# Second norm applied as a token scale behind the up projection, two gelu chunks ahead of the pooling chunks, gate biases loaded in four pieces

## The chip, the cores and the metric

One Trainium2 chip, eight cores, one launch. Each core computes 64 of the 512 tokens (and the tokens before them that it needs) and reads all the weights itself from HBM; the cores exchange nothing. The time is that of the slowest core, in device microseconds. The kernel before takes 1147.41 us, the median of two runs (1146.93 and 1147.88). Each core has TensorE (PE), with its weight loads as a row of their own (PEld), VectorE (DVE), ScalarE (ACT), GpSimd (POOL), and SyncE (SP), which issues the DMAs here.

## What is computed

The reference is one layer of a streaming encoder. Cut to its core (`D = 2048`, `D_FF = 5632`, everything float32):

```
h = rms_norm(x, norm_mix_g) * (1 + sc1) + sh1
z = h @ w_in + b_in                       # x_rnn, g_rnn, x_pool, g_br
ya = rg_lru(conv4(x_rnn)) * gelu(g_rnn)
yb = multiscale_pool(x_pool)              # window means of 2, 4, 8, 16
merged = sigmoid(ga) * (ya @ proj_a) + sigmoid(gb) * (yb @ proj_b)
x = x + gt1 * (merged @ w_out)

h = rms_norm(x, norm_ffn_g) * (1 + sc2) + sh2
up = causal_dwconv(h @ w_up, ffn_conv_w, ffn_conv_b)   # 3 taps
x = x + gt2 * ((silu(up_act) * up_lin) @ w_down)
out = rms_norm(x, final_g)
```

`sh1, sc1, gt1, sh2, sc2, gt2` come from `silu(c) @ ada_w + ada_b`, a product of 2048 by 12288. `rms_norm` divides a token by the root of its mean square: a factor for each token, the same for all channels.

## The kernel before, in words

**Weights.** All weights stream through SBUF in units of 128 x 2048 float32 (1 MB; the weights of a LRU head are half a unit). `stream()` lists them in one order: adaLN blocks mixed with the recurrent branch's `x` and `g` units, then the chunks of `chunks()`. SP issues one load for each unit in that order (line 489). A unit goes into one of nine slots in the late part, and SP waits in order until PE is done with the unit that lay in the slot before, so that the loads follow PE's releases.

**Two halves of a weight.** A float32 product is made of three faster ones. ACT copies a unit rounded into `w_hi` (line 851, one of four buffers), DVE subtracts to get `w_lo` in the place of the unit (line 1147), and PE multiplies low, high and high again with the high and low halves of the tokens (`three`, lines 580 to 582). The stationary operand is the token tile (66 tokens), the moving one 512 weight columns; twelve matmuls make a unit. PE waits for `w_lo` of the unit. The `dn` units (down projection, line 729) and the adaLN units (line 605) are used as plain float32, with no split.

**Chunks.** Behind the LRU heads PE works on chunks of four units, each giving 66 tokens by 512 channels: `gr` (gelu branch), `xp` (pooling branch, 82 tokens), `gb`, `ga`, `pb`, `pa`, `wo`, then eleven groups of `ua`, `ul` and `dn`. A chunk's result is tokens by channels; ACT evicts it to `rows` (`rows_out`, line 951), PE turns it with four transposes against an identity (`turn`, line 748) in the middle of the next chunk, and ACT or DVE goes on from there with channels on partitions (`after_turn`, `later`). Each engine runs a program written out by hand, in the order of the loops `for c ... for k ...` at the end of each engine's block.

**Second norm.** For each of the four `wo` chunks DVE makes the new residual `x2` (line 1317) and `h2f = x2 * gain2` (line 1321), ACT squares `x2` into `sq` (line 986), and PE adds the squares over channels with a matrix of ones, so that each of 128 partitions holds all 66 sums (line 756). Ahead of chunk `("ua", 0)` all engines run a special sequence: PE turns `wo` 3 and adds its squares; DVE makes the variance (line 1350), ACT the root (line 1007), DVE the reciprocal (line 1352); then for each quarter of the channels DVE multiplies by it and adds the shift (lines 1363, 1364), ACT rounds to `h2_hi` (line 1012) and DVE makes `h2_lo` (line 1372). The first product of `ua` 0 waits for the first quarter of `h2_lo`. The eviction of `ua` and `ul` multiplies each token by 0 or 1 (`ROW_AT`), which blanks the tokens before the start of the sequence, as the causal convolution needs.

**Around the first chunks.** The chunk order is `gr` 0, `xp` 0, `xp` 1, `gr` 1, `gr` 2, `gr` 3. In the chunk behind `gr` 0 the last LRU head (number 7) is finished: `lru_decay` and `lru_square` on ACT, `lru_input`, `lru_var`, `lru_rooted`, `lru_scan` on DVE. POOL makes the windows of a `xp` chunk (lines 522 to 535), and ACT waits for them two chunks later, ahead of a weight copy. Behind the load of ("gr", 1, 0) SP issues two transfers of short rows: `x_own` (line 502, 264 bytes a row) and all gate biases (line 503, 1 KB a row). The two lie in columns of `h_lo` that are free by then.

## Time and profile before

| | |
|---|---|
| time, median of two runs | 1147.41 us |
| the profiled execution's own time | 1148.52 us |
| its span, core 6, the slowest | 1146.7 us |
| spans of the eight cores | 1123.6 to 1146.7 us |
| PE busy | 1015.7 us (89%) |
| DVE busy | 798.1 us (70%) |
| ACT busy | 593.4 us (52%) |
| bytes moved, mean rate | 369.37 MB, 322 GB/s |

How to read it: a busy share is an average over stages that have different limits. The profile's fifth table names the engine and line that ended each idle time; the windows give, for a stretch, the busy time of each engine with the number of its instructions, the mean clock granted to PE (1.00 is 2.4 GHz, 0.50 is 1.2 GHz), the share of time in which the sixteen DMA engines were busy, and the rate. Engine rows in brackets are idle time before the row and what ended it.

### The profile page before, as it was taken

To read this page: it belongs to the slowest core of one execution; us is meant where nothing else is said; L and a number is where in the kernel's file an instruction comes from. 1 tells how busy PE (TensorE), PEld (TensorE's weight loads), DVE (VectorE), ACT (ScalarE), POOL (GpSimd) and SP (SyncE) were. 2 spreads that over 40 slices of the span, in tenths; PEclk is the share of its full clock that TensorE was granted. 3 is DMA by queue.
4 is the path that set the end of the run, shared out by engine and by line. 5 is a ranking of instruction groups with operands and counts; after the bars stand their busy time and mean duration, and the time that the engine had idled before them with its cause. 6 is when DMAs were issued, how large, how long until landed. Compare 5 with 4: busy or idle time off the path is not lost.

```text
span 1146.7 us, 11013 instructions; the slowest of 8 cores (1123.6 to 1146.7 us)
## 1 busy us (share of the span) xinstructions
PE 1015.7 (89%) x4336; PEld 602.9 (53%) x4336; DVE 798.1 (70%) x737; ACT 593.4 (52%) x541; POOL 28.2 (2%) x37
## 2 busy tenths in 40 slices
PE   4559689999999758899999999699999889898997
PEld 1116467777777525465555555455554444443454
DVE  2554488798879847678888877687676566756572
ACT  2140435656455647558667656575455344544452
POOL 0000000000000000700000000000000000000000
PEclk9759789999999788879899899889999899899989
DMA  9999999999999979989999999879999999999995
GB/s 290 340 341 338 343 320 302 305 344 314 319 333 311 312 259 307 336 297 303 337 343 331 342 345 339 306 240 343 346 333 346 342 337 343 345 340 341 341 339 190
DMA packets 55166, 369.37 MB, mean 322 GB/s; under 512 B 7851, under 2 KB 9803, under 8 KB 11083
## 3 DMA queue, kind: packets, MB, share of 16 engines
q1 hardware_dynamic: 55115, 368.67, 95.3%
q8 instruction: 34, 0.56, 0.2%
q14 instruction: 17, 0.14, 0.0%
HBM read 368.12 MB, written 0.52 MB: 321 GB/s over the span
## 4 chain that ended last, share of the span: by engine, by line
PE 63%; DMA 22%; DVE 6%; ACT 4%; issue 2%; SPq 1%; POOL 1%; DVEq 0%; ACTq 0%
PE ps L580 13%; PE ps L582 13%; PE ps L581 13%; DMA raw<-ada_w 12%; DMA raw<-w_ua 7%; PE ps L586 6%; PE ps L588 6%; PE ps L587 5%; DVE w_lo L1147 3%; PE ps L729 2%; PE ps L605 2%; ACT w_hi L851 2%; DMA raw<-w_ul 2%; DMA raw<-w_dn 2%; SPq L489 1%
## 5 line engine op out<-in xcount | busy, mean ns | idle before, releaser
L1147 DVE TENSOR_TENSOR w_lo<-raw,w_hi 128x2048 fp32r<-128x2048 f32 (+1 forms) x209 | 466.2, 2253 | 104.8 <-ACT w_hi L851 104.4
L851 ACT ACTIVATE w_hi<-raw 128x2048 fp32r<-128x2048 f32 (+1 forms) x209 | 389.3, 1879 | 158.6 <-DMA raw<-w_ua 57.2
L582 PE MATMUL ps<-w_lo,h_hi 128*66 128x512 f32 (+1 forms) x704 | 297.2, 422 | 0.0
L581 PE MATMUL ps<-w_hi,h_hi 128*66 128x512 f32 (+1 forms) x704 | 296.9, 422 | 0.0
L580 PE MATMUL ps<-w_hi,h_hi 128*66 128x512 f32 x480 | 201.8, 420 | 36.0 <-DVE w_lo L1147 30.6
L1161 DVE SCALAR_TENSOR_TENSOR acc<-raw,cact,acc 128x1024 f32<-128x1024 f32 x92 | 118.1, 1283 | 61.5 <-DMA raw<-ada_w 59.7
L582 PEld LDWEIGHTS ps<-w_lo,h_hi 128*66 128x66 f32 (+1 forms) x704 | 105.5, 150 | 73.4 <-issue 8.4
L581 PEld LDWEIGHTS ps<-w_hi,h_hi 128*66 128x66 f32 (+1 forms) x704 | 105.8, 150 | 66.7 <-issue 7.1
L580 PE MATMUL ps<-w_hi,h_lo 128*66 128x512 f32 (+1 forms) x224 | 98.2, 438 | 26.7 <-DVE w_lo L1147 26.7
L580 PEld LDWEIGHTS ps<-w_hi,h_hi 128*66 128x66 f32 x480 | 70.5, 147 | 95.8 <-DVE w_lo L1147 45.3
L586 PE MATMUL ps<-h_hi,w_lo 128*128 128x512 f32 x256 | 106.9, 417 | 7.8 <-DVE h_lo L1140 4.8
L587 PE MATMUL ps<-h_hi,w_hi 128*128 128x512 f32 x256 | 103.7, 405 | 0.0
L588 PE MATMUL ps<-h_lo,w_hi 128*128 128x512 f32 x256 | 103.6, 405 | 0.0
L729 PE MATMUL ps<-raw,uf 128*64 128x512 f32 x352 | 81.1, 601 | 0.9 <-DMA raw<-w_dn 0.9
L605 PE MATMUL ps<-raw,cact 128*32 128x512 f32 x352 | 54.8, 711 | 27.4 <-DMA raw<-ada_w 24.8
L586 PEld LDWEIGHTS ps<-h_hi,w_lo 128*128 128x128 f32 x256 | 50.6, 198 | 33.9 <-issue 13.9
L580 PEld LDWEIGHTS ps<-w_hi,h_lo 128*66 128x66 f32 (+1 forms) x224 | 34.9, 156 | 53.7 <-DVE w_lo L1147 29.5
L588 PEld LDWEIGHTS ps<-h_lo,w_hi 128*128 128x128 f32 x256 | 50.7, 198 | 11.0
L587 PEld LDWEIGHTS ps<-h_hi,w_hi 128*128 128x128 f32 x256 | 50.9, 199 | 9.7
L857 ACT ACTIVATE sums<-ps 128x512 f32<-128x512 f32 x12 | 7.2, 599 | 92.5 <-PE ps L613 92.5
L1285 DVE TENSOR_TENSOR conv_l<-ps,par_ffn 128x256 f32<-128x256 f32 x11 | 4.7, 425 | 61.1 <-PE ps L748 61.1
L729 PEld LDWEIGHTS ps<-raw,uf 128*64 128x64 f32 x352 | 23.2, 137 | 44.7 <-issue 40.6
(150 smaller groups left out, 811.6 us busy)
## 6 DMA issues: line engine op xcount, KB each, us to landing
raw<-ada_w SPq DMA_DIRECT2D x96, 1024.0 KB, 18.4
raw<-w_ua SPq DMA_DIRECT2D x44, 1024.0 KB, 18.0
raw<-w_ul SPq DMA_DIRECT2D x44, 1024.0 KB, 19.1
raw<-w_dn SPq DMA_DIRECT2D x43, 1024.0 KB, 19.4
raw<-w_x SPq DMA_DIRECT2D x16, 1024.0 KB, 17.4
raw<-w_gr SPq DMA_DIRECT2D x16, 1024.0 KB, 15.3
raw<-w_gb SPq DMA_DIRECT2D x16, 1024.0 KB, 9.8
raw<-w_ga SPq DMA_DIRECT2D x16, 1024.0 KB, 9.3
```

Of the source, the lines that this page charges most:

```text
L489: sp.dma_start(raw[:, slot, half], w_of[key[0]][key[1], key[2], :, half]).then_inc(loaded(key, j)[0], 16)
L580: pe.matmul(out, a_lo, b_hi, start=start, stop=False)
L581: pe.matmul(out, a_hi, b_hi, start=False, stop=False)
L582: return pe.matmul(out, a_hi, b_lo, start=False, stop=stop)
L586: pe.matmul(out, w_l, b_hi, start=start, stop=False)
L587: pe.matmul(out, w_h, b_hi, start=False, stop=False)
L588: return pe.matmul(out, w_h, b_lo, start=False, stop=stop)
L605: mm = pe.matmul(ps[j * TILE:(j + 1) * TILE, ada_bank(i)], small["cact"][:, t:t + 1].broadcast_to([P, TILE]), w[:, j * MC:(j + 1) * MC], s ...
L729: mm = pe.matmul(ps[half, DOWN_BANK + n], uf[:, g % 2, t], down_weights(key, t), start=g == 0 and t < 2, stop=g == GROUPS - 1 and t >= QT - 2)
L851: act.activation(hi, full, ACT.Copy).then_inc(hi_made, 1)
L1147: v.tensor_tensor(lo, full, hi.bitcast(F32), ALU.subtract).then_inc(lo_made, 1)
L1161: v.scalar_tensor_tensor(s, w, c, s, ALU.mult, ALU.add).then_inc(mac, 1)
```

## The change

The norm's factor of a token is the same for all channels, and so is what the matrix product makes of it: `(r * (x2 * gain2) + sh2) @ W` is `r * ((x2 * gain2) @ W) + sh2 @ W`. The changed kernel gives PE the unscaled `x2 * gain2` for 66 tokens and `sh2` as a 67th token, multiplies the 66 rows of the result by `r` and the 67th by 1 when ACT evicts them, and adds the 67th row to the others in the turn: the turn is now a float32 matmul with a constant matrix of 67 rows by 66 columns (an identity, and a last row of 0 or 1 for each token) in place of a transpose. The blanking of tokens is part of the factor and of that last row.

With it: `h2_hi` and `h2_lo` of a quarter are made behind each `wo` chunk. The sums of squares are made as one column of 66 partitions. The special sequence ahead of ("ua", 0) is gone; the turn of `wo` 3 stands behind the first unit of ("ua", 0), its sum of squares behind the third, and the factor is made in the first unit of ("ul", 0). Of the other changes, the chunk order is `gr` 0, `gr` 1, `xp` 0, `xp` 1, `gr` 2, `gr` 3; three operations of the last LRU head stand a unit later on DVE and `keep_rec` two units later on ACT; `x_own` is loaded behind ("gr", 2, 0), and the gate biases in four pieces behind ("gr", 3, 0), ("gr", 3, 2), ("gb", 0, 1) and ("gb", 0, 3). At the end the last turn stands ahead of the sums of squares.

```diff
-    c = [("gr", 0), ("xp", 0), ("xp", 1), ("gr", 1), ("gr", 2), ("gr", 3)]
+    c = [("gr", 0), ("gr", 1), ("xp", 0), ("xp", 1), ("gr", 2), ("gr", 3)]
...
+                    if chunk[0] in ("ua", "ul"):
+                        mm = pe.matmul(ps[:, turn_bank(chunk), t * m:(t + 1) * m], rows[0:SHIFTED, i % 2, t * P:(t + 1) * P],
+                                       const[0:SHIFTED, TURN_AT:TURN_AT + EXT], start=True, stop=True)
+                        continue
...
-                if chunk == ("ua", 0):
-                    turn(before)
-                    square_sums(NQ - 1, EXT, sq2_made, sum2)
...
-                    if k == (0 if c == len(CH) - 2 else 1) and before in turn_at and chunk != ("ua", 0):
+                    if k == (0 if c == len(CH) - 2 or chunk == ("ua", 0) else 1) and before in turn_at:
                         turn(before)
-                    if k == 3 and before[0] == "wo" and chunk[0] == "wo":
-                        square_sums(before[1], EXT, sq2_made, sum2)
+                    if k == (2 if chunk == ("ua", 0) else 3) and before[0] == "wo":
+                        token_sums(before[1])
...
-                scale = const[0:m, ROW_AT:ROW_AT + 1] if name in ("ua", "ul") else 1.0
+                scale = 1.0
+                if name in ("ua", "ul"):
+                    m, scale = SHIFTED, token[0:SHIFTED]
+                    act.wait_ge(token_ready, 1)
...
+            def token_scale():
+                v.wait_ge(sum2, NQ)
+                v.wait_ge(token_set, 1)
+                v.tensor_scalar(token[0:EXT], ps[0:EXT, SUM_BANK, 0:1], 1.0 / D, EPS, ALU.mult, ALU.add).then_inc(var2, 1)
+                v.wait_ge(std2, 1)
+                step(v.reciprocal(token[0:EXT], token[0:EXT]))
+                v.tensor_tensor(token[0:EXT], token[0:EXT], const[0:EXT, ROW_AT:ROW_AT + 1], ALU.mult).then_inc(token_ready, 1)
...
-                    if c == 2 and k == 0:
+                    if c == 2 and k == 1:
                         lru_rooted(HEADS - 1)
                         lru_scan(HEADS - 1)
```

DVE's program around the second norm, before, from the residual of `wo` 2 to the low halves of `ua` 0 and of the last quarters (`w_lo` is the low half of a weight unit, `h_hi` the store in which `h2_hi` and `h2_lo` lie, `rstd_86` the factor):

```order
L1317 SCALAR_TENSOR_TENSOR lo_f<-ps,mod,lo_f 128x66 x4
L1321 TENSOR_TENSOR h2f<-lo_f,gain_99 128x264
L1147 TENSOR_TENSOR w_lo<-raw,w_hi 128x2048
L1350 TENSOR_SCALAR rstd_86<-ps 128x66
L1352 RECIPROCAL rstd_86<-rstd_86 128x66
L1363 TENSOR_TENSOR h2f<-h2f,rstd_86 128x264
L1364 TENSOR_TENSOR h2f<-h2f,mod 128x264
L1363 TENSOR_TENSOR h2f<-h2f,rstd_86 128x264
L1364 TENSOR_TENSOR h2f<-h2f,mod 128x264
L1372 TENSOR_TENSOR h_hi<-h2f,h_hi 128x4x66
L1147 TENSOR_TENSOR w_lo<-raw,w_hi 128x2048
```

The same place in the changed kernel, from the residual of `wo` 3 on (`token` is the factor, one column):

```order
L1332 SCALAR_TENSOR_TENSOR lo_f<-ps,mod,lo_f 128x66 x4
L1336 TENSOR_TENSOR h2f<-lo_f,gain_100 128x264
L1161 TENSOR_TENSOR w_lo<-raw,w_hi 128x2048
L1347 TENSOR_TENSOR h_hi<-h2f,h_hi 128x4x66
L1161 TENSOR_TENSOR w_lo<-raw,w_hi 128x2048 x2
L1379 TENSOR_SCALAR token<-ps 66x1
L1381 RECIPROCAL token<-token 66x1
L1382 TENSOR_TENSOR token<-token,const 66x1
L1161 TENSOR_TENSOR w_lo<-raw,w_hi 128x2048 x3
```

The four multiplications and four additions over 128 x 264 are gone, one `h2_lo` for each `wo` chunk stands behind that chunk's residual, and the factor comes two weight units later.

ACT's program at the same place, before, from the eviction of `wo` 3 (first row) to the rounding of the third and fourth quarter:

```order
L951 ACTIVATE rows<-ps 66x512
L851 ACTIVATE w_hi<-raw 128x2048
L986 ACTIVATE sq<-lo_f 128x264
L851 ACTIVATE w_hi<-raw 128x2048
L1007 ACTIVATE rstd_86<-rstd_86 128x66
L1012 ACTIVATE h_hi<-h2f 128x4x66
L851 ACTIVATE w_hi<-raw 128x2048
L1012 ACTIVATE h_hi<-h2f 128x4x66
L851 ACTIVATE w_hi<-raw 128x2048
L1012 ACTIVATE h_hi<-h2f 128x4x66 x2
```

Changed, from the two weight copies ahead of that eviction to the root:

```order
L868 ACTIVATE w_hi<-raw 128x2048 x2
L971 ACTIVATE rows<-ps 66x512
L868 ACTIVATE w_hi<-raw 128x2048
L1006 ACTIVATE sq<-lo_f 128x264
L1011 ACTIVATE h_hi<-h2f 128x4x66
L1016 ACT_TABLE_LOAD
L1016 ACTIVATE warm<-ones 128x1
L868 ACTIVATE w_hi<-raw 128x2048 x2
L1033 ACTIVATE token<-token 66x1
```

The copies of the first two `ua` units now stand ahead of the eviction, and the root behind the copy of the first `ul` unit.

SP's queue where the short rows are, before (`lo_f<-x_t` is `x_own`), from the eight `xp` loads on:

```order
L489 DMA raw<-w_xp 128x2048 x8
L489 DMA raw<-w_gr 128x2048
L502 DMA lo_f<-x_t 128x16x66
L503 DMA lo_f<-gate_bias 66x16x256
L489 DMA raw<-w_gr 128x2048 x11
```

The same place in the changed kernel, up to the second piece of the biases:

```order
L495 DMA raw<-w_gr 128x2048 x5
L495 DMA raw<-w_xp 128x2048 x8
L495 DMA raw<-w_gr 128x2048
L508 DMA lo_f<-x_t 128x16x66
L495 DMA raw<-w_gr 128x2048 x4
L511 DMA lo_f<-gate_bias 66x4x256
L495 DMA raw<-w_gr 128x2048 x2
L511 DMA lo_f<-gate_bias 66x4x256
```

Before, `x_own` and one transfer of 66 x 16 x 256 followed each other behind one `gr` load and eight `xp` loads; now four more `gr` loads are ahead of `x_own` and the biases come in pieces between loads.

## Rows read from the trace of the kernel before

**Rows 1.** The slowest core: span, mean granted clock of TensorE
```profile
core 6: 1146.7 us, clock 0.882
```

**Rows 2.** Windows of core 6: length, PE, PEld, DVE, ACT, POOL, PEclk, DMA share, GB/s
```profile
490.00:530.00 40.00, 40.00 (x178) 26.62 (x177) 31.14 (x28) 26.38 (x27) 0.00 (x0) 0.81 0.81 284
530.00:740.00 210.00, 202.29 (x863) 121.80 (x860) 166.86 (x111) 134.22 (x88) 0.00 (x0) 0.91 1.00 339
740.00:750.00 10.00, 4.64 (x13) 2.54 (x13) 8.27 (x12) 4.88 (x7) 0.00 (x0) 0.50 0.17 72
...
740.00:760.00 20.00, 14.64 (x53) 8.46 (x53) 16.71 (x20) 11.40 (x12) 0.00 (x0) 0.71 0.44 149
760.00:1130.00 370.00, 341.54 (x1432) 176.78 (x1431) 241.64 (x225) 175.57 (x119) 0.00 (x0) 0.91 1.00 341
```

**Rows 3.** The same columns, 700 to 770 us, on core 1
```profile
700.00:770.00 70.00, 59.75 (x261) 36.68 (x260) 55.82 (x61) 39.92 (x34) 0.00 (x0) 0.87 0.90 303
```

**Rows 4.** Timeline of PE, core 6, second norm: start, us, instructions, [idle before]
```profile
732.10 1.00 PE L756 MATMUL ps<-sq,ones 128*128 128x66 f32 x8
...
733.00 0.47 PE L748 MATMUL ps<-ident,rows 66*128 66x66 f32 x4
...
745.70 0.66 PE L580 MATMUL ps<-w_hi,h_hi 128*66 128x512 f32 x1 [5.36 <-DVE h_hi L1372]
```

**Rows 5.** Chain that ended last, core 6, 700 to 900 us: start, us, what
```profile
732.85 1.91 ACT w_hi L851
...
736.99 0.87 DVE lo_f L1317 x4
...
882.91 19.89 DMA raw<-w_ua
```

**Rows 6.** Timeline of DVE, core 6, at the second norm
```profile
737.88 0.43 DVE L1321 TENSOR_TENSOR h2f<-lo_f,gain 128x264 f32<-128x264 f32 x1
740.14 2.29 DVE L1147 TENSOR_TENSOR w_lo<-raw,w_hi 128x2048 fp32r<-128x2048 f32 x1 [1.82 <-ACT w_hi L851]
```

**Rows 7.** Timeline of ACT, core 6, at the second norm
```profile
728.10 1.28 ACT L990 ACT_TABLE_LOAD   x1
```

**Rows 8.** Timeline of SP, core 6: first issue, us, loads, merged by chunk
```profile
732.29 24.81 SPq L489 DMA_DIRECT2D raw<-w_ua  x4
...
783.90 8.83 SPq L489 DMA_DIRECT2D raw<-w_ua  x4
...
882.91 10.06 SPq L489 DMA_DIRECT2D raw<-w_ua  x4
...
1030.14 9.39 SPq L489 DMA_DIRECT2D raw<-w_ua  x4
```

**Rows 9.** Timeline of PE, core 6, two other pieces: down projection and turn, float32 turn
```profile
798.62 0.46 PE L748 MATMUL ps<-ident,rows 66*128 66x66 f32 x4
799.02 3.65 PE L729 MATMUL ps<-raw,uf 128*64 128x512 f32 x16
804.31 0.45 PE L580 MATMUL ps<-w_hi,h_hi 128*66 128x512 f32 x1 [1.64 <-DVE w_lo L1147]
...
1133.01 1.10 PE L745 MATMUL ps<-both,rows 128*128 128x64 f32 x8
```

**Rows 10.** Timeline of PE, core 6, behind the last LRU head
```profile
431.95 0.72 PE L580 MATMUL ps<-w_hi,h_lo 128*82 128x512 f32 x1 [9.48 <-DVE w_lo L1147]
...
449.88 0.46 PE L580 MATMUL ps<-w_hi,h_lo 128*82 128x512 f32 x1 [3.09 <-DVE w_lo L1147]
...
487.45 0.69 PE L580 MATMUL ps<-w_hi,h_lo 128*66 128x512 f32 x1 [4.59 <-DVE w_lo L1147]
```

**Rows 11.** Timeline of DVE, core 6, end of the last LRU head
```profile
445.30 2.34 DVE L1245 TENSOR_TENSOR_SCAN var<-decay,inp 128x512 f32<-128x512 f32 x2
```

**Rows 12.** Timeline of SP, core 6, at the two transfers of short rows
```profile
422.67 17.52 SPq L503 DMA_DIRECT2D lo_f<-gate_bias  x1
```

**Rows 13.** Windows of core 6, a stretch with PE busy throughout, columns as in rows 2
```profile
660.00:670.00 10.00, 10.00 (x39) 5.91 (x38) 8.26 (x6) 6.82 (x5) 0.00 (x0) 0.81 1.00 351
```

More of the change, by code:

```diff
@@ L750, in turn, with token_sums, square_sums @@
                 mm.then_inc(turned, 1)
-            def square_sums(n, m, made, sem_):
-                pe.wait_ge(made, n + 1)
+            def token_sums(n):
+                pe.wait_ge(sq2_made, n + 1)
                 for t in range(QT):
-                    mm = pe.matmul(ps[:, SUM_BANK if sem_ is sum2 else 0, 0:m], ones[:], sq[:, n % 2, t, 0:m],
+                    mm = pe.matmul(ps[0:EXT, SUM_BANK, 0:1], sq[:, n % 2, t, 0:EXT], ones[:, 0:1],
                                    start=n == 0 and t == 0, stop=n == NQ - 1 and t == QT - 1)
-                mm.then_inc(sem_, 1)
+                mm.then_inc(sum2, 1)
+            def square_sums(n):
+                pe.wait_ge(sq3_made, n + 1)
+                for t in range(QT):
+                    mm = pe.matmul(ps[:, 0, 0:OWN], ones[:], sq[:, n % 2, t, 0:OWN],
+                                   start=n == 0 and t == 0, stop=n == NQ - 1 and t == QT - 1)
+                mm.then_inc(sum3, 1)
             pe.wait_ge(const_ready, 4)
@@ L1100, in _ @@
                         sigmoid(CH[c - 2])
-                    if k == (2 if chunk == ("wo", 0) else 3):
+                    if k == (2 if chunk == ("wo", 0) else 3) and chunk != ("ua", 0):
                         after_turn(before)
@@ L1489, in _ @@
                         out_of_product(before)
-                    if k == (2 if c == len(CH) - 2 or chunk == ("wo", 0) else 3):
+                    if k == (2 if c == len(CH) - 2 or chunk == ("wo", 0) else 3) and chunk != ("ua", 0):
                         if chunk == ("ul", 0):
```

121 lines of the change are left out of this document (58 added, 63 removed).

## The prediction

> **What bounds the kernel now.** I began with the cores, since the time is that of the slowest: core 6 with 1146.7 us [rows 1]. So core 6 is what I follow. Next the windows of core 6 [rows 2]. The reader is to see the last but one number of each row, the share in which the DMA engines were busy. From 530 to 740 us and from 760 to 1130 us it is 1.00 at 339 and 341 GB/s: the weights come as fast as they come anywhere in this kernel, with nothing left between transfers. A unit of 1.049 MB then takes 1.049 / 0.341 = 3.07 us. Between these stretches lies a hole: from 740 to 760 us the share is 0.44, so the engines stood idle for 20 x 0.56 = 11.2 us. There is a smaller hole of 40 x 0.19 = 7.6 us at 490 to 530 us.
>
> The hole at 740 us is the second norm. PE ends the turn of `wo` 3 at 733.47 and begins the first product of `ua` at 745.70 [rows 4]; only the last sums of squares lie between. The chain of waits shows what runs there one after the other [rows 5]: a weight copy on ACT, the residual on DVE, and behind them the factor and the scaling, as the kernel's section tells them. SP's queue shows what this does to the loads [rows 8]: the four loads of `ua` 1 start at 732.29, and the last of them only 24.8 us later, where the four of a chunk take about 10 us else, since each needs a slot that PE has released. After the last release at 732.3 the engines still had work up to about 741.7 (740 plus 0.17 of the ten microseconds from there, [rows 2]), that is 9.4 us or three units in the queue; then nothing until PE had done its first `ua` unit.
>
> Behind the hole the chain is on PE until 882.91 and then goes over to transfers [rows 5]. One could read this as "PE is the bound for 140 us". I read it otherwise: the engines' share is 1.00 all that time [rows 2], so what PE does there is to eat up the units that had landed during the hole. SP's rows agree [rows 8]: three groups from 783.90 to 882.91 us are 33.0 us a group, four from 882.91 to 1030.14 us are 36.8 us a group, which is 12 units x 3.07. PE can do a group in 33.0 us and the DMA engines in 36.8. So from 760 us to the end the time is that of the transfers, and a microsecond of the hole is a microsecond of the kernel.
>
> **Part 1, the norm's sequence.** What goes: the wait of PE from 733.5 to 745.7 us, 12.2 us. What is left in its place I work out from the new order, from the end of `wo` 3 at 732.1 (call it 0):
> - 0.0 to 0.8 sums of `wo` 2 on PE (8 instructions in 1.00 us, [rows 4], overlapping their follower). The first `ua` unit ends at 3.6, the turn at 3.9, the second unit at 6.7. Both weight copies were made earlier on ACT, which now has them ahead of the eviction.
> - DVE: residual and `h2f` of `wo` 3 in 0.87 and 0.43 us [rows 5, 6] from 3.9 on, to 5.2. The low half of the third unit follows, 2.3 us [rows 6], to 7.5. PE waits 0.8 us for it.
> - ACT: square and rounding of a quarter (the size of `h2f`, 0.4 us each) and a table load with a dummy root (1.28 us and a little, [rows 7]), from 4.8 to 7.2, then the copy of the fourth unit (1.91 us, [rows 5]) to 9.1. DVE makes its low half by 11.4; PE waits 0.3 us.
> - ACT copies the first `ul` unit by 11.0 and then stands at the root, which waits for DVE: the low half of that unit to 13.7, then the variance. Root, reciprocal and product end at 14.7. The copy of the second `ul` unit thus ends at 16.1 and its low half at 18.4. PE, done with the first `ul` unit at 17.0, waits 1.4 us.
>
> The new waits add up to some 2.9 us, in pieces of at most 1.4. Queued behind the new wait of ACT are only weight copies. The transfers do not see it: the queue holds three units (9.4 us) at 732 us, PE releases a unit every 3 to 4 us, six in 21 us against 18.4 us of transfers, and 9.4 - 2.8 is still above nothing. So the whole 11.2 us should go. The low bound for this gain is what a core with a longer queue had to give: from 700 to 770 us the share is 0.90 on core 1 [rows 3], which is 7.0 us. I take 11.2 on core 6, with 7 as the other end. The extra rounding of quarters (0.4 us on ACT and on DVE for each `wo` chunk) is hidden: a chunk takes 4 x 3.07 = 12.3 us, of which four copies fill 7.6 on ACT and four low halves 9.2 on DVE.
>
> **Part 2, the turn as a matmul.** The float32 turn stands in the trace at the end of the kernel: 8 instructions in 1.10 us, against 4 in 0.46 us for a turn by transposes [rows 9]. That is 0.64 us more for each of 22 turns, 14 us of PE time. I cost it at nothing: it is hidden by the 3.8 us a group in which PE waits for transfers (36.8 - 33.0), of which it takes 1.3. If that cover is gone it costs up to 14 us; this is a rival below. A rule of the Trainium skill gives less for it: "FP8 and Floating Point Precision", section "TensorE Precision Notes", says that true float32 takes four passes through the array. As an estimate by that page, four turns of 66 columns at 2.4 GHz would take 4 x 4 x 66 / 2400 = 0.44 us, no more than the transposes take now, so nothing in all, where the row has 1.10 us.
>
> **Part 3, the early chunks.** PE has three stalls there: 9.5 us at 431.95, 3.1 at 449.88, 4.6 at 487.45 [rows 10]. The first waits for a weight copy that stands behind `lru_decay` on ACT. That order stays. The second comes from `lru_rooted` and `lru_scan` on DVE (the scan alone 2.34 us, [rows 11]) between two low halves; both move one unit on, and the stall with them: by the same bookkeeping as above it is 1.3 us, and a second one of 3.1 us one unit later, at 454.2 instead of 454.5 us. The third is ACT waiting for POOL's windows of `xp` 1; it stays two chunks behind `xp` 1, so it moves behind `gr` 3, directly ahead of the pooling unit, which has 48 matmuls where others have 12. The bounds: all of the second stall gone, -3.1 us, or the two long gaps between releases now side by side, with an empty queue in the second, +3.1 us (as if one more unit were missed). I take 0. The loads: SP stood at the transfer of all biases for 17.5 us [rows 12], but no chain went through those loads, so nothing is gained by splitting it. The bytes and row lengths are the same. `x_own` and the biases come later, when more loads are ahead of them, and their first readers are still several chunks off.
>
> **Part 4, the end.** The last turn stands ahead of the first sums, but PE works without a break to the last sum in both orders: 0.
>
> **Sum.** Core 6: 1146.7 - 11.2 + 0 + 0 = 1135.5 us of span, 1137.3 us as the profiled execution is timed (1148.52 - 11.2). The median shown is 1.1 us below that execution: 1136.2. I say 1136.
>
> **Rivals.**
> - *The hole is filled in part.* The chain of the factor (root, reciprocal, product) now holds ACT, and if the units of `ua` 0 have not landed when ACT wants to copy them, each of its waits adds up. For: the first `ua` units arrive only shortly before they are needed. Against: the queue of 9.4 us. Gain 5 instead of 11: 1142 us.
> - *PE becomes the bound of the last stage, the one that ends slower than before.* In a window in which PE is busy throughout, 39 matmuls fit in 10 us at a granted clock of 0.81 [rows 13], 0.256 us each. The 96 of a group take 24.6 us, the down projection 4 x 1.83 / 0.81 = 9.0 (3.65 us for two units, [rows 9]), two turns 2 x 1.10 / 0.81 = 2.7, the wait for the low half behind the last turn 2.3 (1.64 in [rows 9] and 0.64 for the longer turn): 38.6 us against 36.8. Over eleven groups that is +20 us, so 1156 us. It decides from a mean clock c with 36.3 x 0.81 / c + 2.3 > 36.8, c below 0.85. The same stage had 0.91 before [rows 2], so I give it little. The Trainium skill ("TensorE: Matmul & The Clock Gate", section "Seeing it yourself") has a rule that speaks for it: once three cores of a die run dense matmuls, a current limiter takes the die to 13/16 of the clock (0.81) and holds it while the load lasts. By that rule this rival would hold; the trace has the 0.81, but not for the whole stage.
> - *The early part gains too.* If the later `xp` chunks let PE release units more evenly, part of the 7.6 us at 490 us goes as well: 5 us more, 1131 us.
> - *It does nothing.* If the slowest core were slow for a reason of its own, removing its hole would still shorten it; only a new hole elsewhere of the same length would undo it: 1147 us.
>
> **How the numbers follow.** Forecast 0.62 (its own range 1133 to 1139), filled in part 0.14, early gain 0.12, nothing 0.05, PE bound 0.07. The range 1130 to 1143 holds the first three but for some misses, 0.84 of the chances. This kernel's measurements can tell about 2% from no change, 23 us. Faster than 1124.5 would take twice the hole: 0.03. Slower than 1170: 0.01. Within 2%: 0.96.
>
> **What would show it.** Right: in the profile after, the DMA share at the second norm stays at 1.00, PE's longest wait there is below 2 us, the chain goes over to transfers soon after the norm, a group of `ua`, `ul`, `dn` takes 36.8 us, and core 6 ends 10 to 12 us earlier. Wrong: groups longer than 37.5 us with PE in the chain, a turn that is not hidden, a hole in the DMA share near 500 us that has grown, or another core being the slowest.

## The result, and the profile after

On the chip of the first comparison the changed kernel takes 1141.13 us, the median of 43 runs (lowest 1136.18); the kernel before takes 1145.95 us there (42 runs, lowest 1140.34). The ratio of after to before is 0.9966, with a 95% interval of 0.9956 to 0.9975; it leaves out the few executions, all far above the rest, in which the cores of one die ran longer at a lower clock. That is 3.9 us faster (4.8 us between the two medians), clear of noise but no change by the measure of 2%. The forecast was 1136, which is 11.4 us below the 1147.41 it started from. So the time lies inside the forecast range of 1130 to 1143, and the gain is less than half of the forecast one.

The profiled execution took 1141.6 us. Its cores (span, mean granted clock):

```profile
core 0: 1127.2 us, clock 0.925
...
core 6: 1136.8 us, clock 0.894
core 7: 1139.8 us, clock 0.889
```

Core 6 went from 1146.7 [rows 1] to 1136.8 us, and core 7 is now the slowest. Cores 6 and 7 set the time on this chip: in the median of the 43 runs they stand at 1138.7 and 1137.1 us with a clock of 0.894 and 0.895, the other six at 1123.4 to 1126.0 us with 0.910 to 0.927.

Core 7 is shown here because it is now the slowest. Its windows after, columns as in [rows 2]; the second norm is in the third row:

```profile
490.00:530.00 40.00, 34.93 (x156) 23.36 (x155) 25.94 (x24) 23.63 (x26) 6.51 (x11) 0.80 0.84 283
500.00:520.00 20.00, 19.30 (x88) 14.25 (x89) 12.86 (x16) 9.88 (x11) 0.00 (x0) 0.69 0.72 258
725.00:745.00 20.00, 18.37 (x94) 11.09 (x92) 15.58 (x18) 13.21 (x13) 0.00 (x0) 1.00 0.99 345
750.00:1120.00 370.00, 349.66 (x1502) 191.37 (x1502) 242.97 (x226) 176.57 (x119) 0.00 (x0) 0.91 1.00 339
```

The hole of 11.2 us in the DMA share is gone (0.99 over the 20 us that hold the turn of `wo` 3 and the factor). PE's timeline there, core 7 after, which answers to [rows 4] (L762 the turn, L770 the column sums, L589 first matmuls of a unit):

```profile
733.76 0.58 PE L770 MATMUL ps<-ones,sq 128*66 128x1 f32 x8
735.13 0.45 PE L589 MATMUL ps<-w_hi,h_hi 128*67 128x512 f32 x1 [0.78 <-DVE w_lo L1161]
737.97 0.41 PE L762 MATMUL ps<-ident,rows 66*128 66x66 f32 x4
742.01 0.45 PE L589 MATMUL ps<-w_hi,h_hi 128*67 128x512 f32 x1 [0.84 <-DVE w_lo L1161]
...
745.91 0.45 PE L589 MATMUL ps<-w_hi,h_hi 128*67 128x512 f32 x1 [0.48 <-DVE w_lo L1161]
752.54 0.45 PE L589 MATMUL ps<-w_hi,h_hi 128*67 128x512 f32 x1 [0.85 <-DVE w_lo L1161]
```

Where one wait of 12.2 us was, there are four of 0.48 to 0.85 us. PE's time from the turn of `wo` 2 to that of `ua` 0 fell from between 38.3 and 39.3 us to between 27.4 and 27.6 us on all eight cores.

SP's groups of `ua` loads in the last stage, core 7 after, for [rows 8]:

```profile
809.15 10.78 SPq L495 DMA_DIRECT2D raw<-w_ua  x4
...
948.98 10.79 SPq L495 DMA_DIRECT2D raw<-w_ua  x4
...
1059.88 9.88 SPq L495 DMA_DIRECT2D raw<-w_ua  x4
```

Four groups of `ua`, `ul`, `dn` from 809.15 are 35.0 us each, the next three 37.0. The chain that ended last shows the same change of the bound, 66 us later than before (882.91, [rows 5]) and on another core:

```profile
931.17 1.05 PE ps L759 x8
935.17 2.21 DVE w_lo L1161
948.98 20.13 DMA raw<-w_ua
```

So the norm's part went as the prediction says. What that doesn't explain is why so little of it arrives. Two things are visible in this pair of profiles. Core 7 comes to the turn of `gr` 0 at 439.4 us after and at 434.4 us before, ahead of every instruction that the change moves, so single executions differ by several microseconds. And from the turn of `gr` 0 to that of `gr` 3 PE took 0.3 to 3.8 us longer on every core, 78.5 us in place of 76.6 in the mean of the eight.

### The profile page after: what moved, and what is told of

Its sections match the earlier page's. It is cut to its first block, busy times and chain, and to the rows that moved or that the text cites. A ratio compares the mean times of both kernels' runs of the same rounds, so it can differ in the third digit from the quotient of the medians.

```text
span 1139.8 us, 11188 instructions; the slowest of 8 cores (1121.5 to 1139.8 us)
## 1 busy us (share of the span) xinstructions
PE 1023.1 (90%) x4424; PEld 615.3 (54%) x4424; DVE 793.4 (70%) x731; ACT 592.8 (52%) x542; POOL 28.2 (2%) x38
## 4 chain that ended last, share of the span: by engine, by line
PE 41%; DVE 7%; DMA 7%; ACT 3%; POOL 2%; issue 1%; DVEq 0%; ACTq 0%; POOLq 0%
PE ps L589 12%; PE ps L591 12%; PE ps L590 12%; DMA raw<-w_ua 7%; DVE w_lo L1161 5%; PE ps L738 3%; ACT w_hi L868 2%; PE ps L759 1%; POOL win_a L537 1%; POOL win_b L537 1%; PE ps L754 0%; POOL pooled L543 0%; PE ps L778 0%; DVE tap L1300 0%; DVE lo_f L1332 0%
## 5 line engine op out<-in xcount | busy, mean ns | idle before, releaser
L590 PE MATMUL ps<-w_hi,h_hi 128*67 128x512 f32 (+2 forms) x704 | 294.8, 419 | 0.0
L591 PE MATMUL ps<-w_lo,h_hi 128*67 128x512 f32 (+2 forms) x704 | 294.6, 419 | 0.0
L589 PE MATMUL ps<-w_hi,h_hi 128*67 128x512 f32 (+1 forms) x480 | 200.6, 418 | 26.1 <-DVE w_lo L1161 26.0
L591 PEld LDWEIGHTS ps<-w_lo,h_hi 128*67 128x67 f32 (+2 forms) x704 | 104.9, 149 | 72.0 <-issue 5.2
L590 PEld LDWEIGHTS ps<-w_hi,h_hi 128*67 128x67 f32 (+2 forms) x704 | 105.2, 149 | 66.1 <-issue 4.6
L589 PE MATMUL ps<-w_hi,h_lo 128*66 128x512 f32 (+1 forms) x224 | 97.0, 433 | 26.0 <-DVE w_lo L1161 26.0
L589 PEld LDWEIGHTS ps<-w_hi,h_hi 128*67 128x67 f32 (+1 forms) x480 | 70.3, 146 | 83.5 <-DVE w_lo L1161 38.8
L614 PE MATMUL ps<-raw,cact 128*32 128x512 f32 x352 | 56.2, 724 | 30.8 <-DMA raw<-ada_w 27.6
L589 PEld LDWEIGHTS ps<-w_hi,h_lo 128*66 128x66 f32 (+1 forms) x224 | 34.6, 154 | 53.1 <-DVE w_lo L1161 29.0
```

The source lines that it names most:

```text
L589: pe.matmul(out, a_lo, b_hi, start=start, stop=False)
L590: pe.matmul(out, a_hi, b_hi, start=False, stop=False)
L591: return pe.matmul(out, a_hi, b_lo, start=False, stop=stop)
L614: mm = pe.matmul(ps[j * TILE:(j + 1) * TILE, ada_bank(i)], small["cact"][:, t:t + 1].broadcast_to([P, TILE]), w[:, j * MC:(j + 1) * MC], s ...
```

## The experiments

**How they are compared.** Chips differ by more than the effect (the kernel before has cores at 1122 us on one and at 1134 us on another), so only kernels on one chip are compared; the chips of the experiments are called A to E, and none is that of the result. In many runs pairs of cores have a lower clock, which blurs the slowest core. Beside the ratio I therefore give the *mean span at full clock*: the cores of a timed run whose granted clock was 0.93 or more, averaged for each run with at least four of them, then over the runs, with the standard error of that mean. "Idle" is the idle time of the transfers, one minus the DMA share, summed over windows of 5 us; "the early stretch" goes from the turn of `gr` 0 to that of `gr` 3.

**The two halves of the change, chip A.** `norm_only` is the changed kernel with the early part put back:

```diff
-    c = [("gr", 0), ("gr", 1), ("xp", 0), ("xp", 1), ("gr", 2), ("gr", 3)]
+    c = [("gr", 0), ("xp", 0), ("xp", 1), ("gr", 1), ("gr", 2), ("gr", 3)]
...
-                    if c == 2 and k == 1:
+                    if c == 2 and k == 0:
                         lru_rooted(HEADS - 1)
```

and so for `lru_input`, `lru_var` and `keep_rec`, with one transfer of biases behind `x_own` at ("gr", 1, 0). `early_only` is the kernel before with these edits the other way round. `turn_before` is the kernel before with the `ua` and `ul` turns as float32 matmuls:

```diff
+                    if chunk[0] in ("ua", "ul"):
+                        mm = pe.matmul(ps[:, turn_bank(chunk), t * m:(t + 1) * m], rows[0:m, i % 2, t * P:(t + 1) * P],
+                                       ident[0:m, 0:m], start=True, stop=True)
+                        continue
```

`one_bias` is the changed kernel with one transfer of all biases behind `x_own` in place of four.

> The changed kernel with everything ahead of the wo chunks as it was: old chunk order, old places of the last LRU head's operations, x_own and one transfer of all gate biases behind (gr,1,0). Theory A (the early part gives back what is missing): this kernel is about 10 us faster than before, ratio 0.991, since the hole at the second norm (about 10 us on cores 6 and 7) is gone and nothing is paid early. Theory B (the 22 float32 turns give it back): about 4 us faster, ratio 0.9965, the same as the whole change, with groups of ua, ul, dn that take over 37 us. Theory C (both): between, 6 to 8 us.

> The kernel before with only the early part of the change: chunk order gr0, gr1, xp0, xp1, gr2, gr3, the moved LRU operations, x_own behind (gr,2,0) and the gate biases in four pieces. Theory A: 4 to 6 us slower than before, ratio 1.004 to 1.005, and from the turn of gr0 to that of gr3 PE takes 2 to 5 us longer. Theory B: no change, ratio 1.000, within 1 us. The prediction had 0 here with bounds of 3.1 us either way.

> The kernel before, with the turns of ua and ul as float32 matmuls against the identity (66 rows) in place of transposes; the second norm as it was. It adds 22 x 0.64 = 14 us to PE in the last stage and nothing else. Theory A, and the prediction: hidden, ratio 1.000, since PE waits for transfers there. Theory B: 3 to 6 us slower, because PE is the bound of the groups behind the norm on the slow cores. If PE were the bound all the time it would be 14 us slower.

> The changed kernel with the gate biases in one transfer, directly behind x_own at (gr,2,0), in place of four pieces. If the pieces matter (they stand between weight loads and break up the stream of 1 MB units, or they spare SP its long wait), this differs from the changed kernel by more than 1 us; the prediction says 0, so ratio 0.9966 against before as the whole change.

| | ratio to before, 95% | mean span at full clock, us |
|---|---|---|
| before | | 1122.9 +- 0.2 |
| norm_only | 0.9965 (0.9942 to 0.9988) | 1120.0 +- 0.2 |
| turn_before | 1.0022 (1.0002 to 1.0042) | 1124.2 +- 0.3 |
| one_bias | 1.0019 (0.9989 to 1.0048) | 1123.1 +- 0.3 |
| early_only | 1.0101 (1.0048 to 1.0153) | too few such cores |

`norm_only` gains 2.8 us on the kernel before, and the early part (`one_bias` against `norm_only`) costs 3.0 us. In each of the six runs of `early_only` some pair of cores stood at a clock of 0.91 or less, so its ratio says little.

That the gain is 2.8 and not 11 has its reason in the hole. In the traces of `turn_before`, whose norm is that of before, the hole is 2.8 to 5.9 us on the eight cores of this chip, 4.2 in the mean. One row of core 3, around its second norm:

```profile
715.00:735.00 20.00, 14.67 (x56) 8.41 (x57) 16.86 (x20) 12.23 (x12) 0.00 (x0) 0.78 0.87 288
```

That is 20 x 0.13 = 2.6 us where [rows 2] had 11.2. `turn_before` and `norm_only` have the same early part and both have the float32 turns; they differ in the norm's sequence (and in the order at the very end). Between these two the mean span falls from 1124.2 to 1120.0, by 4.1 +- 0.4 us. That is the whole hole: a microsecond of it was worth a microsecond, as the prediction has it. The other 1.3 +- 0.4 us are what `turn_before` lies above the kernel before, so on this chip the turn did not come for nothing.

The hole is not largest on the cores that are behind: in the trace of before, cores 4 and 5 ended at 1123.6 and 1128.8 us, much as cores 0 to 3 did (1124.0 to 1127.4), and had holes of some 10 us. It goes with PE's clock in the stage ahead, from the turn of `pa` 0 to that of `wo` 2. Cores 0 to 3 had 0.95 to 0.97 there and holes of 5.0 to 7.3 us, cores 4 and 5 had 0.94 and 10.1 to 10.2 us, cores 6 and 7 had 0.92 and 9.3 to 11.2 us, and the cores of `turn_before` 0.99 to 1.00 with 2.8 to 5.9 us. A PE that runs slower there releases slots later, so fewer loads are queued when the wait of 12 us begins. That last step is reasoning; no run changed the clock of that stage alone.

**Is the turn hidden? Chip B.** `double_turn` is `norm_only` with each float32 turn made twice into the same place:

```diff
-                        mm = pe.matmul(ps[:, turn_bank(chunk), t * m:(t + 1) * m], rows[0:SHIFTED, i % 2, t * P:(t + 1) * P],
-                                       const[0:SHIFTED, TURN_AT:TURN_AT + EXT], start=True, stop=True)
+                        for _ in range(2):
+                            mm = pe.matmul(ps[:, turn_bank(chunk), t * m:(t + 1) * m], rows[0:SHIFTED, i % 2, t * P:(t + 1) * P],
+                                           const[0:SHIFTED, TURN_AT:TURN_AT + EXT], start=True, stop=True)
```

> norm_only with each float32 turn of ua and ul made twice into the same place (the second result is the one read; nothing of the output changes). It adds 22 turns of about 0.55 us (1.10 us for 8 matmuls), 12 us of PE time in the last stage. If the last stage is bound by transfers with cover to spare, as the prediction had it (36.8 against 33.0 us a group, of which the first turn took 1.3 and this takes another 1.1): within 1 us of norm_only, ratio 0.9965. If the cover is used up by the first turn (float32 turns alone in the kernel before cost 2.5 us of 1130, with an interval of 0.2 to 4.7): up to 12 us more, ratio up to 1.007. Every core whose group stays at 36.8 to 37 us speaks for the first.

The ratio to before is 0.9955 (0.9916 to 0.9994). PE's turn and SP's loads of `ua` on core 1:

```profile
903.61 1.90 PE L758 MATMUL ps<-const,rows 67*128 67x66 f32 x16
```

```profile
789.71 10.37 SPq L495 DMA_DIRECT2D raw<-w_ua  x4
...
1047.70 10.60 SPq L495 DMA_DIRECT2D raw<-w_ua  x4
```

Sixteen instructions in 1.90 us, and seven groups in 258.0 us, 36.9 us each. In `norm_only` the same seven groups of core 1 take 257.9 us. An extra 0.9 us for each turn vanished in PE's wait for weights: the mean span at full clock is 1130.8 +- 0.3, not above the 1132.8 +- 0.5 of `order_only` and the 1133.2 +- 0.4 of `lru_only`, which ran beside it and have the single turn. `norm_only` itself did not run on this chip. So `norm_only`'s ratio of 0.9965 is the very number that I had written for turns that give the gain back, and it came about otherwise. The 1.3 us of `turn_before` stay unexplained: a second turn cost nothing, so PE as the bound of the last stage does not explain them.

**The early part: which edit? Chips B and C.** `order_only` is `norm_only` with the new chunk order (and `x_own` and the biases behind ("gr", 2, 0)), `lru_only` is `norm_only` with the LRU head's operations moved. `windows_later` is `norm_only` with ACT's wait for the windows of `xp` 1 two weight copies later:

```diff
-                    if k == 2 and CH[c - 2][0] == "xp":
-                        for g in (2 * CH[c - 2][1], 2 * CH[c - 2][1] + 1):
+                    j = {("xp", 0): 0}.get(CH[c - 2]) if k == 2 else {("xp", 1): 1}.get(CH[c - 3]) if k == 0 else None
+                    if j is not None:
+                        for g in (2 * j, 2 * j + 1):
```

> The changed kernel's second norm and turns, with the new chunk order (gr 0, gr 1, xp 0, xp 1, gr 2, gr 3), but the last LRU head's operations on DVE and ACT in their old units, and the gate biases in one transfer behind x_own. Beside norm_only (ratio 0.9965 to before), this adds the order alone. Theory A (what the early part gives back comes from the order: the wait for POOL's windows stands directly ahead of the pooling unit, where the two long gaps between releases lie side by side): ratio about 1.000 to 1.002, 4 us above norm_only, and in the trace the 5 us stall of PE one unit ahead of the pooling unit, with the transfers idle behind it. Rival B (it comes from the LRU head's operations, which made two stalls of 1.3 and 2.9 us out of one of 3.1): ratio 0.9965, as norm_only. If both share it: 0.998 to 0.999.

> The changed kernel's second norm and turns, with the old chunk order and the gate biases in one transfer at the old place, but the last LRU head's input, variance and root and scan on DVE one unit later and keep_rec on ACT two units later, as in the change. Theory A (the order is what costs): ratio 0.9965 to before, as norm_only. Rival B (the moved operations cost): 0.9985 to 1.000, that is 2.5 to 4 us above norm_only. In the trace I expect stalls of PE of about 1.3 and 2.9 us behind the turn of gr 0 where norm_only has one of 3.1.

> norm_only, with ACT's wait for POOL's windows of xp 1 two weight copies later (behind the first copy of gr 3 in place of the third of gr 2); the old chunk order leaves room for it, the new one does not. PE's stall of 5.1 us there should be gone or below 1 us, as POOL is done 5 us after ACT begins to wait and two units are 6.2 us. If a stall in the early part costs time only where the queue of loads runs empty behind it (norm_only has 1 to 4 us of idle transfers there): 1 to 4 us below norm_only, ratio 0.993 to 0.9955. If the transfers stay busy through that stall anyway: 0.9965, as norm_only. A new wait at the pooling unit for pooled_lo would show as a stall of PE there.

Ratios 0.9937 (0.9898 to 0.9977), 0.9985 (0.9957 to 1.0013) and 0.9948 (0.9907 to 0.9989). No `norm_only` ran beside them, and the chip had many cores of low clock, so they don't split the 3 us. `windows_later` took the stall from 5.1 us to between 1.2 and 1.6, but at the full clock it stands at 1132.3 +- 0.7, within a microsecond of `order_only`. That speaks against a stall costing its length; as the anchor is missing and all cores of its trace were at a clock of 0.89 to 0.91, it doesn't show it.

On chip C the changed kernel itself ran beside `norm_only` (`changed_again`, `norm_again`). `pool_apart` moves the pooling unit two units away from the wait for the windows, and `old_order` is the changed kernel with the early part of before, but with `x_own` and the four transfers of biases where the change has them. The edit of `pool_apart`:

```diff
-    return [("pw", 0, 0)] + own if chunk == ("gb", 0) else own
+    return own[:2] + [("pw", 0, 0)] + own[2:] if chunk == ("gb", 0) else own
...
-                    if units_of(chunk)[0][0] == "pw" and k == 2:
+                    if chunk == ("gb", 0) and k == 4:
                         pool_out()
```

> The changed kernel as it is, for a comparison on one chip with norm_again, pool_apart and old_order. By the theory (the norm part gains its hole of 4 to 11 us, the early part gives about 4 us back) it stands 3 to 5 us above norm_again, at a ratio of 0.996 to 1.000 to before. If the early part costs nothing, as the prediction had it, the two are equal.

> norm_only once more (the change without the new chunk order, without the moved operations of the last LRU head, with one transfer of biases at its old place), beside the changed kernel on one chip. Theory: 3 to 5 us below changed_again, ratio to before 0.990 to 0.9965, the lower the more low-clock cores the chip shows, as the hole at the second norm was 9 to 11 us on cores of low clock and 4 to 7 us on the others. Rival (early part costs nothing): equal to changed_again.

> The changed kernel with the pooling unit two weight units later, behind the first two of gb 0, so that it no longer stands one unit behind the wait for POOL's windows; its eviction on DVE moves with it. Nothing else is changed: all three stalls of PE stay. Theory (the early part costs because the two long gaps between releases lie side by side: the queue of loads is empty behind the 5 us wait, and the pooling unit runs at a lowered clock): the idle time of the transfers from 64 to 84 us behind the turn of gr 0 falls from about 7 us to 4 us, the pooling unit takes 5.8 us in place of 7, and the kernel comes out 2 to 4 us below changed_again. Rival (it is the sum of the stalls alone): same time as changed_again within 1 us.

> The changed kernel with the old chunk order and the LRU head's operations in their old units, but x_own behind gr 2 and the gate biases in four pieces, as in the change. It differs from norm_again in these transfers alone. Theory (no chain goes through these loads; the pieces are hidden): equal to norm_again within 1 us. Rival (short rows of 1 KB between loads of the weights make the transfers slower or come too late): 1 to 3 us above, with a stall of DVE at the first bias. A gain is possible too: norm_only has a stall of PE of 2.0 us 33 us behind the turn of gr 0, right after the transfer of all biases, where before had 1.0 and the changed kernel 1.2; if that goes, up to 1 us less.

| | ratio to before, 95% | mean span at full clock, us |
|---|---|---|
| before | | 1133.6 +- 0.4 |
| changed_again | 1.0014 (0.9992 to 1.0036) | 1136.0 +- 0.4 |
| norm_again | 0.9982 (0.9961 to 1.0002) | 1133.1 +- 0.4 |
| pool_apart | 1.0010 (0.9978 to 1.0042) | 1135.8 +- 0.6 |
| old_order | 0.9976 (0.9953 to 0.9999) | 1132.4 +- 0.3 |

The early part costs 3.0 us here too, and the later transfers of short rows nothing (`old_order` against `norm_again`, -0.7 +- 0.5). My theory of the two gaps side by side fell: `pool_apart` gains 0.2 +- 0.7 us where I had expected 2 to 4. Its windows on core 4 (20 us from 64 us behind the turn of `gr` 0, then 27 us) come first, the same two stretches of `changed_again`, core 4, second:

```profile
496.00:516.00 20.00, 20.00 (x97) 13.97 (x95) 14.97 (x17) 11.95 (x14) 0.00 (x0) 0.76 0.81 291
516.00:543.00 27.00, 27.00 (x118) 16.05 (x117) 24.68 (x16) 21.42 (x13) 0.00 (x0) 1.00 0.88 292
```

```profile
498.00:518.00 20.00, 20.00 (x95) 14.60 (x94) 12.44 (x15) 9.80 (x12) 0.00 (x0) 0.74 0.84 292
518.00:545.00 27.00, 27.00 (x119) 15.87 (x118) 26.65 (x18) 22.77 (x17) 0.00 (x0) 1.00 0.98 328
```

The second stretch has a share of 0.88 in place of 0.98: the pooling unit, which releases no slot for long, takes its toll where it now stands. What both first stretches share is a clock of 0.74 to 0.76.

**Neither, one, the other, both: chip D.** `norm_third` is `norm_only` once more, `order_again` is `order_only`, `lru_again` is `lru_only`, and `changed_third` is the changed kernel.

> Neither move: the second norm, the turns and the column sums alone. The anchor of the four. Ratio to before 0.9965 and 0.9982 on two chips so far; expected 0.996 to 0.999, and 3.4 us of mean core span below changed_third.

> The new chunk order alone, beside norm_third. If the order carries the loss: 3 us or more above norm_third. If the moved LRU operations carry it: equal to norm_third within 1 us. If the two add up evenly: 1.5 to 2 us above. From the time between the turns of gr 0 and gr 3 (74.7 us in norm_only, 75 to 77 in order_only at full clock, 78.8 with both) I expect 1 to 2 us.

> The moved operations of the last LRU head alone, beside norm_third. If they carry the loss: 3 us or more above norm_third. If the order does: equal within 1 us. From the same stretch (75.3 to 76.2 us in lru_only at full clock, against 74.7) I expect 1 us.

> Both moves, and the biases in four pieces: the changed kernel. Expected 3 to 4 us of mean core span above norm_third. If order_again and lru_again lie 1 to 2 us above norm_third each, the two simply add; if both lie at 0, the loss is one that needs both at once (the transfers' queue drained by the stall behind the scan before the long wait comes).

| | ratio to before, 95% | mean span at full clock | early stretch, mean of cores | idle to the turn of `pa` 0 |
|---|---|---|---|---|
| before | | 1121.8 +- 0.2 | | |
| norm_third | 0.9993 (0.9960 to 1.0027) | 1119.3 +- 0.3 | 74.1 | 3.2 |
| order_again | 0.9978 (0.9964 to 0.9991) | 1119.7 +- 0.3 | 75.0 | 4.7 |
| lru_again | 0.9995 (0.9954 to 1.0036) | 1119.8 +- 0.2 | 75.4 | 4.9 |
| changed_third | 0.9979 (0.9951 to 1.0007) | 1122.3 +- 0.2 | 78.0 | 8.0 |

Each move alone costs 0.4 us, no more than its error (0.4 and 0.3), and both together cost 3.0 +- 0.3. The stalls of PE don't explain that: 10.3 us in sum on core 3 of `order_again`, 11.3 us on core 5 of `changed_third`. The granted clock goes with it, and that shows best inside one kernel. In `order_again` cores 3 and 4 have the same stalls (3.2, 2.0 and 5.1 us; 3.1, 2.0 and 5.0 us), and this is what follows the last of them, core 3 and then core 4:

```profile
486.00:490.00 4.00, 2.83 (x7) 1.56 (x8) 3.98 (x4) 3.92 (x4) 0.00 (x0) 0.67 0.98 336
490.00:494.00 4.00, 4.00 (x29) 3.35 (x27) 4.00 (x3) 3.70 (x3) 0.00 (x0) 0.90 0.81 289
494.00:498.00 4.00, 4.00 (x32) 3.56 (x32) 1.55 (x5) 0.22 (x1) 0.00 (x0) 1.00 0.62 246
498.00:502.00 4.00, 4.00 (x22) 2.50 (x21) 3.72 (x7) 1.92 (x5) 0.00 (x0) 1.00 0.73 264
...
485.00:489.00 4.00, 3.61 (x9) 2.07 (x10) 3.98 (x4) 3.92 (x4) 0.00 (x0) 0.50 0.99 330
489.00:493.00 4.00, 4.00 (x26) 3.33 (x25) 3.80 (x3) 2.87 (x3) 0.00 (x0) 0.75 0.68 229
493.00:497.00 4.00, 4.00 (x27) 4.00 (x26) 0.00 (x0) 0.26 (x1) 0.00 (x0) 0.67 0.56 217
497.00:501.00 4.00, 4.00 (x12) 2.47 (x12) 3.21 (x9) 0.00 (x0) 0.00 (x0) 0.50 0.49 143
```

On core 4 the clock is at 1.2 GHz behind the stall, rises, and falls a second time in the pooling unit, while PE is busy; PE does 12 matmuls in 4 us instead of 22, slots come free later, and the share falls to 0.49. Its early stretch is 77.4 us against 73.2, its span 1123.3 against 1120.3. Cores 0, 4 and 7 of that execution have this second fall and average 1123.6 us; the four that have none average 1120.8 (core 1, at 1118.2, has one of some 2 us). In `changed_third` all eight cores have it, seven of them for 6 to 7 us; on core 3, with 1118.8 us the fastest, it lasts 3. In `norm_third` no core stands at 0.50 for longer than about 4 us at a time. Over the sixteen cores of `norm_third` and `order_again` the early stretch follows the time at 1.2 GHz around the last stall and the pooling unit: 73.1 to 73.2 us on the seven cores with 3 us of it, 74.6 to 74.8 us on the six with 6, 77.2 to 77.7 us on the three with 13. The mean spans of the three groups are 1119.8, 1120.5 and 1123.6 us.

**The clock as the cause: chip E.** `filler` gives PE something to do during the wait:

```diff
+                        if key == ("gr", 3, 3):
+                            pe.wait_ge(gates_made, HEADS)
+                            for _ in range(10):
+                                pe.matmul(ps[:, GATE_BANK, 0:P], ones[:], ones[:], start=True, stop=True)
                         product(chunk, key[2])
```

> The changed kernel with ten float32 products of the matrix of ones with itself (128 x 128) ahead of the product of (gr, 3, 3), where PE waits 5.1 us for the low half behind POOL's windows. Nobody reads their result; the bank is overwritten by the pooling unit. At full clock they take about 4.5 us and lie in the wait. If the lowered clock behind that wait is what costs (theory): the granted clock stays near 1.00 through the pooling unit, the time between the turns of gr 0 and gr 3 falls by 2 to 4 us, the transfers' idle time in the early part falls from 8 to about 5 us, and the kernel comes out 2 to 3 us of mean core span below changed_fourth. If the waits themselves are what costs, and the clock only goes with them: equal to changed_fourth within 0.7 us, or longer by what the filler overhangs the wait.

> The changed kernel as it is, the anchor for filler on one chip: granted clock at 0.50 for about 8 to 14 us around the pooling unit on nearly every core, 77 to 79 us between the turns of gr 0 and gr 3. Ratio to before 0.997 to 1.001, as on the three chips before.

The filler and the wait behind it, core 3:

```profile
484.07 2.39 PE L847 MATMUL ps<-ones 128*128 128x128 f32 x20
489.34 0.45 PE L589 MATMUL ps<-w_hi,h_lo 128*66 128x512 f32 x1 [2.87 <-DVE w_lo L1165]
```

The filler took 2.4 us, half of what I reckoned, so 2.9 us of the wait remain. The next work begins no earlier, only at another clock. Windows of core 3 in `filler`, then in `changed_fourth`:

```profile
487.00:491.00 4.00, 1.66 (x7) 1.01 (x8) 4.00 (x3) 3.92 (x7) 0.00 (x0) 1.00 1.03 268
491.00:495.00 4.00, 4.00 (x33) 3.56 (x31) 3.98 (x4) 4.00 (x4) 0.00 (x0) 1.00 0.88 348
495.00:499.00 4.00, 4.00 (x22) 4.00 (x22) 1.76 (x1) 0.97 (x1) 0.00 (x0) 0.53 0.82 340
```

```profile
485.00:489.00 4.00, 1.70 (x4) 1.00 (x5) 4.00 (x3) 3.92 (x7) 0.00 (x0) 0.62 1.05 242
489.00:493.00 4.00, 4.00 (x14) 2.48 (x12) 3.98 (x4) 2.87 (x3) 0.00 (x0) 0.53 0.81 326
493.00:497.00 4.00, 4.00 (x35) 4.00 (x34) 1.72 (x1) 2.17 (x2) 0.00 (x0) 0.90 0.85 334
497.00:501.00 4.00, 4.00 (x17) 3.42 (x17) 1.29 (x6) 0.00 (x0) 0.00 (x0) 0.50 0.47 147
```

Right behind the wait the clock is at 1.00 (33 matmuls in 4 us where 14 stood). The fall in the pooling unit still comes on most cores. So in this pair it was the first fall that went, where in `order_again` the second one made the difference: what goes with the loss is the time at 1.2 GHz in sum, about 13 us on each core of `changed_fourth` and none to 10 on those of `filler`. On the cores that have 2.4 GHz around it, the early stretch falls from 78.0 us (four cores) to 75.0 us (six), the idle time to the turn of `pa` 0 from 6.2 to 4.4 us, and the mean span at full clock from 1123.4 +- 0.4 to 1120.9 +- 0.6 us, by 2.6 +- 0.7 us. By the slowest core the two can't be told apart (ratios 1.0013, 0.9969 to 1.0056, and 1.0021, 0.9991 to 1.0051), as pairs of cores at a low clock set the time in both. So the lowered clock is a cause of the loss and not only a companion: the waits end where they ended, and most of the loss goes. The size rests on this one pair and on the cores at full clock.

## Why the prediction was right and wrong

Two terms of the sum failed. The 11.2 us for the hole held for the core and the execution it was read from and was too much for most others, and the 0 for the early chunks measured +3.0 us. Part by part:

- **What bounds the kernel.** Right. In the last stage the share is 1.00 before and after, and 22 further turns on PE (`double_turn`) left the group at 36.9 us.
- **Part 1, the norm's sequence.** The mechanism was right: no hole left, PE 11 to 12 us earlier, and on chip A the norm's sequence alone gained 4.1 us with a hole of 4.2. The new waits were four of 0.48 to 0.85 us, 2.95 in sum; I had listed three of 0.8, 0.3 and 1.4, which make 2.5 and not the 2.9 that I wrote. Mis-sized was the term of the sum, "11.2 on core 6". It was read from one execution, 2.6 us above the median of its kernel, on a core at a clock of 0.882. At full clock the hole was 2.8 to 5.9 us, and the norm's part with its turns gained 2.8, 0.5 and 2.4 us on three chips; my other end, 7 us from core 1, was still too high for them. On the chip of the result, where cores 6 and 7 set the time, the profiles do give 11.2 and 9.3 us of hole filled. How much of it arrives in the median there stays open, as `norm_only` did not run there.
- **Part 2, the turn.** Right in its size, and its price of 0 is shown only in part. The turn measured 1.00 to 1.11 us at full clock, as the row for the end of the kernel had it, and a second one on top cost nothing (`double_turn`). But the kernel before with these turns (`turn_before`) took 1.3 +- 0.4 us more than without, and no trace says why. The four-pass estimate of 0.44 us by the Trainium skill ("FP8 and Floating Point Precision", section "TensorE Precision Notes") is less than half of that.
- **Part 3, the early chunks.** This is the step whose price failed outright: "I take 0" measured +3.0 us on each of three chips. The stalls came as worked out (1.3 and 2.9 us in place of 3.1, and 5.1 us ahead of the pooling unit), but I priced them by their sum and by the queue at full clock. What I left out is what PE does behind a stall: at 1.2 GHz it releases slots half as fast, just when the pooling unit, one long unit of 48 matmuls, releases none. Of the bounds, +3.1 was the right end by size, and that was luck: its reason, the two gaps side by side, fell with `pool_apart`.
- **Part 4, the end.** Nothing in the traces speaks against 0; no run tested it alone.
- **The rivals.** "Filled in part" gave a time of 1142 near the result, but not its mechanism: the hole was filled wholly. "PE bound" did not come on the chip of the result: the last stage had a mean clock of 0.91 on core 7 after, as on core 6 before. The Trainium skill ("TensorE: Matmul & The Clock Gate", section "Seeing it yourself") has a die held at 13/16 while the load lasts. The traces agree in part: in `changed_fourth` cores 4 and 5 stood at 0.81 for 158 us on end, while cores 6 and 7 of the same die kept a mean of 0.94 over the whole execution. This is core 4:

```profile
873.00:1031.00 158.00, 154.57 (x612) 83.48 (x611) 99.59 (x88) 72.63 (x48) 0.00 (x0) 0.81 1.00 339
```

A group took 37.2 us there, where I had priced 38.6 and the transfers alone take 36.8. So even with the clock that the rival asks for it would have cost 0.4 us a group, and not 1.8. "The early part gains" had the wrong sign.
- **The sum.** The profiles of core 6, from the turn of `gr` 0 on, differ by 7.3 us, those of core 7 by 6.0. With a hole of 11.2 and 9.3 us gone, 3.9 and 3.3 us were given back. The idle time of the transfers says where only in part. Up to the turn of `pa` 0 it grew from 7.2 to 9.8 us on core 6, but fell from 8.2 to 7.0 on core 7 (mean of the eight: 6.6 to 8.4). From 15 us behind the turn of `ua` 0 to the landing of the last weights it grew from 2.5 to 5.5 and from 2.8 to 3.7 us. Core 6 stood at 1.2 GHz for 13 us of the early stretch before as after, where core 7 went from 10 to 13, so it had less to lose there. The early part is in this pair of profiles too, with some 2 us in the mean of the cores, and it is not the whole of what is missing. From one profile to the other the kernel gained 6.9 us, between the medians 4.8. The rest is open: it is the size by which one execution of this kernel differs from the next.

**The better version.** The second norm without the new chunk order and the moved LRU operations (`norm_only`, `norm_again`, `norm_third`) is at full clock 2.8, 0.5 and 2.4 us below the kernel before, on chips A, C and D, and 3.0 us below the changed kernel wherever both ran (on A below `one_bias`). By the slowest core its ratio to before excludes 1 on chip A alone. The changed kernel as it is shows no gain on chips C, D and E: its ratios there are 1.0014, 0.9979 and 1.0021, each with an interval that holds 1.

## What to carry to other kernels

Where transfers are the bound, price a stall by the hole that it leaves in the DMA share, and read that hole on all cores and in more than one execution: here the same wait of PE, some 12 us long, left a hole of 2.8 us on one core and of 11.2 on another, and the cores whose PE had run at the lower clock before it had the larger holes. When a change shifts two waits that were each harmless, look at the granted clock behind them; what a stall costs can lie in the slower work after it, the more so when a unit that holds its buffers long comes next. Before reordering to remove a wait, see whether the queue runs empty behind it at all.

## What the runs showed of the hardware

The granted clock fell to 0.50 a second time with PE busy (0.50, 0.75, 0.67, 0.50 in four windows of 4 us), in `order_again` on some cores of one execution and not on others with the same stalls; what decides it was not found. Where it came, it began in the pooling unit or right behind it, and it moved with that unit: on core 2 of `changed_third` the stall ended at 486.7, the pooling unit ran from 491.9 and the clock fell at 495.8 us, and on core 2 of `pool_apart` these times are 497.9, 509.0 and 513.8 us. Low clocks of 0.81 came in pairs of cores: in one run of `one_bias` the mean clocks were 0.939, 0.937, 0.914, 0.915, 0.887, 0.886, 0.940, 0.941 for cores 0 to 7. A stage that took 41.5 to 42 us between the turns of `gr` 3 and `pa` 0 took 47.5 on such cores. And the kernel before had cores at 1121.8, 1122.9 and 1133.6 us in the mean on three chips, all at a clock of 0.93 or more.
